# Layer 2's last gate moved into the experts' scaled copies, x moved into TensorE's row sums, and the closing norm done in halves

**Profile.** One profiled execution on the slowest core, in us unless ns is written; L12 is line 12 of the kernel. 1 busy time (PEld: TensorE's weight loads), 2 busy tenths in 40 slices (PEclk: granted clock), 3 DMA queues, 4 the chain that ended last, 5 costly groups with the idle time before them and its releaser, 6 DMA issues.

```text
span 2037.5 us, 32263 instructions
## 1 busy us (share of the span) xinstructions
PE 1851.7 (91%) x13126; PEld 1245.8 (61%) x13127; DVE 865.4 (42%) x2021; ACT 555.8 (27%) x1031; POOL 467.0 (23%) x523
## 2 busy tenths in 40 slices
PE   4899999879888799999999999999999999999766
PEld 2668688744444588777666677455656555656432
DVE  3145644353331332624776323254444444444226
ACT  4132612411211251524676213011111111111111
POOL 1000000022221100011542000134444553544320
PEclk9999999979999899999999999989999999999898
DMA  8655541479999642154776143479999999999877
GB/s 346 248 213 201 207 186 63 158 285 416 417 417 418 246 161 78 63 106 108 150 140 130 62 176 124 157 293 403 388 373 407 411 412 388 411 391 408 317 279 294
DMA packets 103192, 532.31 MB, mean 261 GB/s; under 512 B 28082, under 2 KB 28386, under 8 KB 48380
## 3 DMA queue, kind: packets, MB, share of 16 engines
q1 hardware_dynamic: 64208, 457.73, 56.8%
q0 software_dynamic: 36256, 64.54, 11.6%
q10 hardware_dynamic: 2572, 7.81, 1.1%
HBM read 524.34 MB, written 51.90 MB: 283 GB/s over the span
## 4 chain that ended last, share of the span: by engine, by line
PE 75%; DMA 14%; DVE 5%; ACT 3%; issue 2%; SPq 0%; ACTq 0%; POOL 0%; POOLq 0%; DVEq 0%
PE ps L254 31%; PE ps L1764 19%; PE ps L1838 10%; DMA arena<-in_egu 9%; DMA arena<-in_ada 4%; PE ps L1730 3%; PE ps L414 2%; PE ps L3146 1%; PE ps L1825 1%; PE ps L3172 1%; PE ps L2293 1%; PE ps L1086 1%; DMA arena<-y_rows 1%; PE ps L1092 1%; PE ps L351 1%
## 5 line engine op out<-in xcount | busy, mean ns | idle before, releaser
L1764 PE MATMUL ps<-arena 128*64 128x256 f32 x4096 | 478.9, 388 | 47.1 <-DMA arena<-in_egu 37.6
L1764 PEld LDWEIGHTS ps<-arena 128*64 128x64 f32 x4096 | 297.3, 140 | 247.0 <-issue 60.8
L254 PE MATMUL ps<-arena 128*128 128x256 f32 (+4 forms) x1268 | 313.8, 405 | 9.1 <-DVE arena L1294 3.8
L254 PEld LDWEIGHTS ps<-arena 128*128 128x128 f32 (+1 forms) x1268 | 215.2, 191 | 91.9 <-issue 67.7
L1838 PE MATMUL ps<-arena 128*64 128x512 f32 x1024 | 242.3, 602 | 11.0 <-DVE arena L1833 3.4
L1718 POOL DMA_INDIRECT y_rows<-arena x160 | 160.7, 1005 | 387.4 <-DVE arena L1869 318.0
L1712 POOL DMA_INDIRECT arena<-h_rows,arena x160 | 183.6, 1147 | 272.2 <-DVE arena L1704 118.4
L1833 DVE COPY arena<-ps 128x256 f32<-128x256 f32 (+1 forms) x96 | 36.5, 380 | 395.0 <-PE ps L1825 323.6
L1812 ACT ACTIVATE arena<-ps 128x256 f32<-128x256 f32 (+1 forms) x96 | 33.5, 349 | 490.9 <-PE ps L1764 302.8
L3110 POOL DMA_DIRECT2D arena<-in_nabias x160 | 85.5, 542 | 283.2 <-PE ps L2988 156.3
L1838 PEld LDWEIGHTS ps<-arena 128*64 128x64 f32 x1024 | 66.5, 136 | 105.9 <-issue 101.1
(11 more groups left out here) (437 smaller groups left out, 2685.5 us busy)
## 6 DMA issues: line engine op xcount, KB each, us to landing
arena<-in_egu SPq DMA_DIRECT2D x204, 1024.0 KB, 10.7
arena<-in_ed SPq DMA_DIRECT2D x102, 1024.0 KB
arena<-in_ada SPq DMA_DIRECT2D x48, 1024.0 KB
arena<-in_win SPq DMA_DIRECT2D x37, 1024.0 KB
arena<-y_rows SPq DMA_DIRECT2D x20, 1024.0 KB
arena<-in_nabias POOLq DMA_DIRECT2D x96, 128.0 KB, 5.5
arena<-in_wout SPq DMA_DIRECT2D x8, 1024.0 KB
h_rows<-arena ACTq DMA_DIRECT2D x8, 512.0 KB, 2.9
```

Of the source, the lines that this page charges most:

```text
L254: z = pe.matmul(o, l, r, start=start and i == 0, stop=stop and i == len(pairs) - 1, skip_group_check=check)
L1764: z = pe.matmul(b[64 * j:64 * j + 64, 256 * s:256 * s + 256], XV[:, c, 64 * h:64 * h + 64], wk(k)[:, j * 256:j * 256 + 256], start=k == 0, ...
```

**Old kernel.**

| what | value |
| --- | --- |
| time, median of 3 | 2034.59 us (2030.16 to 2038.88) |
| the profiled execution's own time | 2039.37 us |
| its span | 2037.5 us |
| PE busy | 1851.7 us (91%) |
| DVE busy | 865.4 us (42%) |
| ACT busy | 555.8 us (27%) |
| POOL busy | 467.0 us (23%) |
| chain that ended last | PE 75%, DMA 14%, DVE 5%, ACT 3%, issue 2% |
| row loads of the last part (L2263) | 16 of 1 MB, issued from 1975.93 us on |

**Computes.**

```python
    y = moe_ffn(h2, w_router, b_router, w_e_gate, w_e_up, w_e_down, w_sh_gate, w_sh_up, w_sh_down)
    return x + g_ffn * y.reshape(b, s, d)
...
        yb = swiglu(h_pad[tok], w_e_gate[e], w_e_up[e], w_e_down[e]) * wt[:, None]
        return acc.at[tok].add(yb), None
...
    return swiglu(h, w_sh_gate, w_sh_up, w_sh_down) + routed[:n]
...
def rms_norm(x, g):
    xf = x.astype(jnp.float32)
    y = xf * lax.rsqrt(jnp.mean(xf * xf, -1, keepdims=True) + NORM_EPS)
    return (y * g.astype(jnp.float32)).astype(x.dtype)
```

**Change tried.** In layer 2 both parts' turned rows are copied by ScalarE, and both results by VectorE, which multiplies by the token's weight and by the gate GFF in one instruction (a view GHV holds the gate's two halves on the two halves of the partitions; it is made once by two copies). The results of the further blocks are made by VectorE too. The shared expert's output is multiplied by the gate as it leaves PSUM, and x is added to it by VectorE in four instructions placed after experts 8, 10, 12 and 14, so that TensorE's sum holds x. TensorE's last matmuls finish one half of 512 columns before the other. In the closing part VectorE joins the halves as they come, directly into x, multiplies by the norm's gain while ScalarE squares, and the scaling by the root is split: VectorE one half, ScalarE the other. It is done for each tile before the next one starts, and not one tile behind. The diff is cut to its core; left out are the address of GHV, the numbers of the loop's semaphore steps, and the waits of SyncE, GpSimd and TensorE that follow from the rest.

```diff
@@ -1736,13 +1737,10 @@
             if e >= 2:
                 w.wait_ge(*x.st.to("g", e - 2))
             act.activation(XB[e % 2][:, 0:512], banks.of(x.st, "xt", u).ap, ACT.Copy).then_inc(*x.st.up("act", "xe", u))
-
-        def dve_xrows(dve, w, x, e):
             if x.V == 2:
-                w.wait_ge(*x.st.to("xt", 2 * e + 1))
-                if e >= 2:
-                    w.wait_ge(*x.st.to("g", e - 2))
-                dve.tensor_copy(XB[e % 2][:, 512:1024], banks.of(x.st, "xt", 2 * e + 1).ap).then_inc(*x.st.up("dve", "xe", 2 * e + 1))
+                w.wait_ge(*x.st.to("xt", u + 1))
+                act.activation(XB[e % 2][:, 512:1024], banks.of(x.st, "xt", u + 1).ap, ACT.Copy).then_inc(
+                    *x.st.up("act", "xe", u + 1))
 
         def sp_expert(sp, w, x, e):
             for i in range(2):
@@ -1854,18 +1852,26 @@
                     pe_down_part(pe, bs[1].ap, T, wv, 1)
             pe_down_part(pe, bs[0].ap, T, wv, 0).then_inc(*st.up("pe", "d", e))
 
-        def act_down(act, w, x, u):
-            w.wait_ge(*x.st.to("d", u // x.V))
-            w.wait_ge(*x.st.to("ws", u // 2))
-            if u >= NY:
-                w.wait_ge(*x.st.to("yo", u - NY))
-            act.activation(YB[u % NY], banks.of(x.st, "dv", u).ap, ACT.Copy, scale=WS[:, u:u + 1]).then_inc(*x.st.up("act", "y", u))
+        GHV = A[:, WREST_AT:WREST_AT + 512]
+
+        def dve_gate_halves(dve, w, x):
+
+            w.wait_ge(*x.st.to("part", 2))
+            w.wait_ge(*v2.to("gf", "G", 1))
+            for h in range(2):
+                p = slice(64 * h, 64 * h + 64)
+                dve.tensor_copy(GHV[p, :], GFF[p, 512 * h:512 * h + 512]).then_inc(*x.st.up("dve", "gh", h))
 
         def dve_down(dve, w, x, u):
             w.wait_ge(*x.st.to("d", u // x.V))
             w.wait_ge(*x.st.to("ws", u // 2))
             if u >= NY:
                 w.wait_ge(*x.st.to("yo", u - NY))
+            if x.V == 2:
+                w.wait_ge(*x.st.to("gh", 1))
+                dve.scalar_tensor_tensor(YB[u % NY], banks.of(x.st, "dv", u).ap, WS[:, u:u + 1], GHV, ALU.mult,
+                                         ALU.mult).then_inc(*x.st.up("dve", "y", u))
+                return
             dve.tensor_scalar(YB[u % NY], banks.of(x.st, "dv", u).ap, WS[:, u:u + 1], None, ALU.mult).then_inc(
                 *x.st.up("dve", "y", u))
 
@@ -1913,8 +1919,6 @@
                     act_gate(act, w, x, e)
                 if e + 1 < x.E:
                     act_xrows(act, w, x, e + 1)
-                if e and x.V == 2:
-                    act_down(act, w, x, 2 * (e - 1))
                 if x.V == 1:
                     act_ctx(act, w, e)
 
@@ -1944,8 +1947,8 @@
                     for q in range(NP4):
                         dve_rows(dve, w, x, q)
                     dve_mask(dve, w, x, NP4)
-                if e + 1 < x.E:
-                    dve_xrows(dve, w, x, e + 1)
+                    if x.V == 2:
+                        dve_gate_halves(dve, w, x)
                 q = x.pair_at(e)
                 if q is not None:
                     if q + 1 < x.NP:
@@ -1953,7 +1956,10 @@
                     dve_tokens(dve, w, x, q, "nr")
                     dve_rows(dve, w, x, q)
                 if e:
-                    dve_down(dve, w, x, x.V * e - 1)
+                    for v in range(x.V):
+                        dve_down(dve, w, x, x.V * (e - 1) + v)
+                if x.V == 2 and e in (8, 10, 12, 14):
+                    dve_base(dve, w, (e - 8) // 2)
                 if e == 1:
                     dve_loop_tables(dve, w, x)
                 elif e == 2:
@@ -2046,6 +2052,11 @@
 
         def further_weight(dve, n):
             return dve.tensor_reduce(LIX[n][3], number_at(n)[:, 3:6], AXX, ALU.add)
+
+        def further_result(dve, x, n):
+            if x.V == 2:
+                return dve.scalar_tensor_tensor(LYB[n], psum[6 + n], LIX[n][3], GHV, ALU.mult, ALU.mult)
+            return dve.tensor_scalar(LYB[n], psum[6 + n], LIX[n][3], None, ALU.mult)
 
         def further_fetch(pool, x, n):
             return pool.indirect_dma_start(XG[n], None, x.H, bass.IndirectOffsetOnAxis(ap=LIX[n][0], axis=0),
@@ -2134,6 +2145,9 @@
                         dve.wait_ge(sv, v_at(i, j, LS1))
                         further_row(dve, m).then_inc(sv, 1)
                         further_weight(dve, m).then_inc(sv, 1)
+                        dve.wait_ge(sp_, p_at(i, j, LD))
+                        dve.wait_ge(L.sem(f"yo{j}"), i * 16 + 16)
+                        further_result(dve, x, j).then_inc(sv, 1)
 
         def pe_further(pe, w, x, L):
             w.wait_ge(*x.st.to("nov"))
@@ -2186,9 +2200,6 @@
                         act.activation(XB[j][:, 0:512], psum[j], ACT.Copy).then_inc(sa, 1)
                         act.wait_ge(sp_, p_at(i, j, LG1))
                         act.activation(HB[j][:, 0:128], psum[3 + j][:, 0:128], ACT.Silu).then_inc(sa, 1)
-                        act.wait_ge(sp_, p_at(i, j, LD))
-                        act.wait_ge(L.sem(f"yo{j}"), i * 16 + 16)
-                        act.activation(LYB[j], psum[6 + j], ACT.Copy, scale=LIX[j][3]).then_inc(sa, 1)
 
         def pool_further(pool, w, x, L):
             st = L.st
@@ -2284,13 +2295,16 @@
                 w.wait_ge(*st.to("acc", t - 1, 1))
             for half in range(2):
                 pe.matmul(bs[half].ap, ident, more[:, half * 512:half * 512 + 512], start=True, stop=False)
+            last = x.K // 2 - 1
             for k in range(2, x.K // 2):
                 s = ring.of(st, "rows", t, k)
                 w.wait_ge(*s.landed)
-                for i in range(2):
-                    for half in range(2):
+                for half in range(2):
+                    for i in range(2):
                         c = 1024 * i + 512 * half
-                        z = pe.matmul(bs[half].ap, ident, s.ap[:, c:c + 512], start=False, stop=k == x.K // 2 - 1 and i == 1)
+                        z = pe.matmul(bs[half].ap, ident, s.ap[:, c:c + 512], start=False, stop=k == last and i == 1)
+                    if k == last and half == 0:
+                        z.then_inc(*st.up("pe", "half", t))
                 z.then_inc(*st.up("pe", "summed", t, k))
 
         xa = Experts("a", 32, 1, 2, m1v, M1, w1v, H1, a["egu1"], a["ed1"], Y1)
@@ -3569,15 +3583,23 @@
                     *sh.up("dve", "h", j, 1))
             for t in range(4):
                 for half in range(2):
+                    c = slice(half * 512, half * 512 + 512)
                     w.wait_ge(*sh.to("d", t, half))
-                    dve.tensor_copy(acc3[:, t, half * 512:(half + 1) * 512], banks.of(sh, "d", t, half).ap).then_inc(
+                    w.wait_ge(*v2.to("gf", "G", 1))
+                    dve.tensor_tensor(acc3[:, t, c], banks.of(sh, "d", t, half).ap, GFF[:, c], ALU.mult).then_inc(
                         *sh.up("dve", "acc", t, half))
+
+        def dve_base(dve, w, t):
+
+            w.wait_ge(*sh.to("acc", t, 1))
+            w.wait_ge(*v2.to("x", t))
+            dve.tensor_tensor(acc3[:, t, :], acc3[:, t, :], x3[:, t, :], ALU.add).then_inc(*cb.up("dve", "base", t))
 
 
         ov = out.rearrange("(t p) d -> p t d", p=128)
         FN = MSA
         TSUM = [YBALL[:, 1024 * i:1024 * i + 1024] for i in range(2)]
-        ssx, rx = small[:, 0:4], small[:, 4:8]
+        ssx, rx = small[:, 0:8], small[:, 8:12]
 
         def sp_xb(sp, w):
             sp_more(xb, (3, NS + 10), [(sh, ("d", 3, 1)), (xb.st, ("part", 2)), (xb.st, ("xg", 0))])
@@ -3604,14 +3627,18 @@
             act_experts(act, w, xb)
             act_further(act, w, xb, fb)
             for t in range(4):
-                w.wait_ge(*cb.to("x", t))
-                if t:
-                    w.wait_ge(*cb.to("sq", t - 1))
-                act.activation(XBALL[:, 0:1024], x3[:, t, :], ACT.Square, accum_out=ssx[:, t:t + 1]).then_inc(
-                    *cb.up("act", "sq", t))
-                if t:
-                    act_root(act, w, cb, ("f", t - 1), rx[:, t - 1:t])
-            act_root(act, w, cb, ("f", 3), rx[:, 3:4])
+                for half in range(2):
+                    c = slice(512 * half, 512 * half + 512)
+                    w.wait_ge(*cb.to("x", t, half))
+                    if t:
+                        w.wait_ge(*cb.to("sq", t - 1, half))
+                    act.activation(XBALL[:, c], x3[:, t, c], ACT.Square, scale=1.0 / 32.0,
+                                   accum_out=ssx[:, 2 * t + half:2 * t + half + 1]).then_inc(*cb.up("act", "sq", t, half))
+                act_root(act, w, cb, ("f", t), rx[:, t:t + 1])
+                w.wait_ge(*cb.to(("f", t), "rstd"))
+                w.wait_ge(*cb.to("scaled", t))
+                act.activation(x3[:, t, 512:1024], TSUM[t % 2][:, 512:1024], ACT.Copy, scale=rx[:, t:t + 1]).then_inc(
+                    *cb.up("act", "out", t, 1))
 
         def dve_xb(dve, w):
             dve_experts(dve, w, xb, fb)
@@ -3619,29 +3646,30 @@
```

(52 more changed lines are left out.)

**Outcome.** New time over old: 0.9954, so close to no change.

The kernel after takes 2024.62 us (median of 13 runs, 2018.08 to 2030.83), the kernel before 2034.01 us (13 runs, 2025.07 to 2038.88). The ratio is 0.9954, 95% interval 0.9938 to 0.9969: 9.4 us less, between 6.3 and 12.6. The profiled execution of after took 2022.46 us, its span is 2020.4 us. So the two profiled spans differ by 17.1 us, more than the medians do; the part of this that is chance has to be taken out before the traces are read.

A forecast was written before the change was run, and what follows sets the result against it. Transfers and TensorE were taken to bound the experts' loop, late VectorE the end. 7.6 us less at the end, one off for waits and collisions, half added for further blocks, came to 7 us: 2027.5 us, range 2021.0 to 2033.0.

The forecast's parts named there:

- main step: Closing part: VectorE, late before, keeps up after the change, so TensorE's end sets the time; 7.6 us less.
- Where the gain lies, and its size: End of the kernel: from TensorE's end at 2023.5 us to 2029.9 with the store, against 2037.5.
- one for waits and collisions: Closing part: 1 us taken off the gain for VectorE's waits inside a tile and stores colliding with loads.
- About 9 us of a tile on VectorE: Closing part: VectorE's time for a tile falls from about 9 us to about 7.5, with short waits for the root.
- The halved output: Last tile's finish: the output pass, halved, takes 0.7 us before the 3.0 us store.
- I expect nothing from the loop: Layer 2's experts' loop: no gain, as transfers (99% busy) and TensorE limit it and later results fit VectorE's idle time.
- The further blocks: Further blocks: a few tenths, counted as half a us, as ScalarE loses an instruction ahead of the copy TensorE awaits.
- The rival that didn't come: Experts: later results hold TensorE back, 0.25 us in each of 64, 2043.5 us; chance 0.05 for slower by over 0.5%.

**Why the prediction was right in its main step, and where it missed.**

It said 2027.5 us, 7 us less, mostly from the end. Measured were 2024.62 us and 9.4 us less (6.3 to 12.6).

**The main cause.** Before, VectorE was the pace of the last stage (from the first row sum to the end of the span): 10.35 us for each tile of 128 tokens, while TensorE, which waits for the rows, needed 9.95, and the span ended 13.7 us after TensorE's last sum. The change takes the passes for the gate and for x (about 1.23 us each for a tile) from VectorE, lets VectorE add its own sum to each half of TensorE's as that half is ready (the joins by halves), and shortens the closing norm. Then the chain of waits runs back to the row transfers, and the last stage takes 49.6 us instead of 56.7: 7.1 us. With the gate's pass away and the joins by halves it took 53.0 us, with the x pass away too and the closing norm as before 51.6 us and the whole kernel 2024.95 us, not to be told from the full change. With the closing norm in halves alone it took 55.0 us, and with the copies in the experts' loop divided anew alone 56.7, as before.

**What the 7.1 us are made of.** From TensorE's last sum to the end of the span it was 13.7 us and is 6.3: 7.4 us less. VectorE came 2.2 us late to the last join (2026.05 us, the sum ended at 2023.83); half of that join is now done before (0.6 us); gate and x are gone (2.5 us); and from there to VectorE's and ScalarE's last instruction it took 4.6 us and takes 2.5 (2.1 us). Against this, TensorE's last sum ends 0.3 us later, counted from the first row sum (43.3 us, 43.0 before). So the backlog that VectorE had built up is 2.2 us of the gain; the larger part is shorter work on the last tile itself.

**Where the gain lies, and its size: right.** The forecast put the end at TensorE's last sum plus a half join, the pass for the norm's gain, root and reciprocal, and a halved output, plus 3 us for the store: 6.4 us from TensorE's end to the end of the span, against 6.3 measured (2014.09 to 2020.4). Root and reciprocal were put at 0.8 us and took 0.5. The whole stage was forecast 7.6 us shorter, less one for waits and collisions, so 6.6; 7.1 was measured. Of the one us, 0.3 came, as TensorE's later last sum.

**"About 9 us of a tile on VectorE": mis-sized.** The prediction had a tile's time on VectorE fall from about 9 us to about 7.5. Before it was 10.35 us, and after 7.9 (1988.50 to 1996.38 us, waits of 0.7 us for TensorE and the root among them). The 9 us are the instructions; in each tile VectorE also waited 1.24 us for the norm's square root of the tile before, which ScalarE takes. ScalarE took its work in the order of the program, the squares of tile t (1.15 us) first and then the root of t - 1, so that the finish that was put one tile behind to hide the wait met the next tile's squares instead. The Trainium skill, "TensorE: Matmul & The Clock Gate", section "Architectural detail: the array is 16× 32×32, not 1× 128×128", says that the queues of ScalarE and VectorE are strictly first in, first out; the trace agrees, with the root at 2020.59 us right behind the squares begun at 2019.54, though VectorE had written its input by 2019.57. Finishing each tile at once makes this wait 0.27 us. It changes no sum above: with both passes away and the closing norm as before, VectorE still waited 0.96 us for TensorE's last sum.

**The halved output.** It was put at 0.7 us; ScalarE's half took 0.72 us (the last link of the chain), VectorE's 0.49 us. VectorE's full pass, which multiplied by the scalar and by the gain, had taken 1.28 us, so its half costs less than half. The Trainium skill, "VectorE: DVE Perf Modes", section "Mode 2×_2P — use both read ports for one tensor", says that an operation on one tensor in SBUF and a scalar can make two results per cycle, and that one on two tensors cannot; the trace agrees as far as it goes: 0.49 us for 512 columns times a scalar, 1.22 us for 1024 columns times a tensor, less than half the time for half the columns. ScalarE's half is the longer one and sets the end.

**"I expect nothing from the loop": missed by 0.8 us that is shown, and up to 2.6.** The prediction read the steady loop, and there the step held: TensorE and the transfers are the limit, and the later results and the additions of x cost next to nothing (545.35 us from the fourth expert's silu, ScalarE's first instruction on its products, to the last one's, and 545.15 in a second execution of the kernel before). But the first three experts were not read. There the copy of the second part's rows stood among VectorE's work on token numbers, and TensorE waited behind it: from the second silu to the fourth it took 20.23 us in all three traces with the old copies and 19.45 in all five with the new. The whole loop took 578.2 to 579.8 us with the old copies and 575.4 to 577.2 with the new. Of this difference 1.4 us on average lies between the first silu and the second, where TensorE's granted clock was 0.50 for a stretch whose length differed from trace to trace; how much of it is the change stays open. With only the rows' copies moved, the kernel took 2032.7 us against 2033.42 (ratio 0.9996, interval 0.9984 to 1.0008), so the times don't confirm a gain in the loop.

**The further blocks: half of what was said.** In the loop for blocks of tokens beyond an expert's second part, the forecast had 0.5 us, from an instruction that ScalarE loses ahead of the copy that TensorE waits for; it was 0.25. From the last expert to the first row sum nothing was gained.

**The sum.** 7.1 us at the end and about 2 us between the first expert's silu and the first row sum (653.1 us on average with the old copies, 651.2 with the new) make 9, against 9.4 measured. So close a match is partly luck: the 9.4 has an interval of 6.3 to 12.6, and in two later sets of executions the kernel before had medians of 2033.42 and 2032.34 us, not 2034.01. Executions with a lower mean granted clock are longer, and those of the kernel after had more clock (0.977 on average, 0.975 for 40 of the kernel before). Compared at the same clock, the gap is 7.8 us at 0.976 (2024.17 us, 3 executions, and 2032.01 us, 8) but 4.8 us at 0.973 (2030.26 us, 2 executions, and 2035.09 us, 7). That is rough, as the mean clock depends on the kernel too. The rest of the 17.1 us between the first two profiled spans is tied to the change by no run; 4.9 us of it lies ahead of all that was changed.

**The rival that didn't come.** The results' later copies could have held TensorE back through PSUM or the scatters. With all copies divided anew and nothing else, the kernel took 2031.57 us against 2033.42, and the loop was no longer.

**What to carry to other kernels.**

When an engine with a small busy share (VectorE's 42%) ends the kernel, read the last stage by its chain: an engine whose list runs on without a gap there is the limit. A pass taken from it pays its own length on the last tile, and beside it the backlog that it removes. Here the backlog was gone with the first of two passes, and the second paid only its own length. A pass over the sum can often be folded into copies made long before, in gaps of a stage that another engine limits. Before a gain is read off two traces, compare them at a point ahead of the change, and look for the same mark in a second execution of the old code.

**What the runs showed of the hardware that was not expected.**

Two executions of one program can differ in ways that look like a mechanism: in one, ScalarE's silu started 0.3 to 0.9 us late in 25 of 64 experts, in another of the same code in none. And much of the scatter of the times goes with the mean granted clock: of the kernel after, four executions at 0.979 to 0.981 took 2018.1 to 2020.7 us, the two at 0.973 took 2029.7 and 2030.8 us.

The switch of ScalarE's table to the one for the root took 1.28 us once in the last stage. Before, VectorE waited 2.67 us at that tile; after, where the load starts while VectorE is at the pass for the gain, 0.97 us. The Trainium skill, "ScalarE: Activation LUTs", section "What ACT_TABLE_LOAD costs", gives 1283 ns for the load, and the trace agrees. The page adds a drain of 1380 ns, 2.66 us in all for every switch; here the measurement differs, as the root began 1.30 us after the squares' sum had been read (2008.92 to 2010.22 us before), which is the load alone.
